# A decoder trunk in float32 on eight cores: the first pieces of x laid out contiguously, a PSUM bank swapped for the gate sums, and two reorderings around the first attention pairs

### Which function is being tuned?

```
def fox_attention(h, w_qkv, w_f, b_f, w_o):      # 16 heads of 64
    q, k, v = jnp.split(h @ w_qkv, 3, axis=-1)
    log_f = jax.nn.log_sigmoid(h @ w_f + b_f)
    cum = jnp.cumsum(log_f, axis=1)
    logits = q_i . k * HEAD_DIM ** -0.5 + (cum[query] - cum[key])      # causal
    return softmax(logits) @ v @ w_o

def reference(x, ...):
    h = x
    for i in range(2):
        h = h + mixers[i](rmsnorm(h, norm_mix[i]))        # fox_attention, pool_mixer
        h = h + jnp.square(relu(rmsnorm(h, norm_mlp[i]) @ w1[i])) @ w2[i]
    return rmsnorm(h, final_norm)
```

### Which lines change?

Four edits. **Layout:** on the host, x is written piece after piece, each piece contiguous with its 128 rows behind one another, where before the pieces were cut out of rows of 1024 columns (4 KB apart). `X_LANDED[n]` says how many columns of the same tile lie before piece n. Sizes, number and order of the transfers stay. **Bank:** the gate's sums go to bank 6 instead of 3; `scores(0)` no longer waits for `ncol_done`, and the sums' matmuls wait for `row_done` instead, since bank 6 held the row that ACT copied before. **Evictions:** four of the eight `logits(1, t)` now stand ahead of the two `probs(0, h)`. **Split:** unit 8, the first of v(1), is split by ACT and DVE one pair sooner.

```
+X_LANDED = [sum(b - a for k2, a, b in X_PIECES[:n] if k2 == k) for n, (k, _, _) in enumerate(X_PIECES)]
...
-        K1_BANK, COL_BANK = 7, 3
+        K1_BANK, COL_BANK = 7, 6
...
-                sp.dma_start(x_stage[k][:, c0:c1], x_t[k][:, c0:c1]).then_inc(x_in[n], 16)
+                piece = x_t[P * (k * T + X_LANDED[n]):P * (k * T + X_LANDED[n] + c1 - c0)]
+                sp.dma_start(x_stage[k][:, c0:c1], piece.rearrange("(p t) -> p t", p=P)).then_inc(x_in[n], 16)
...
             k_part(1, 1)
+            for t in range(NT // 2):
+                logits(1, t)
             probs(0, 0)
             probs(0, 1)
-            for t in range(2):
+            for t in range(NT // 2, NT):
                 logits(1, t)
-            for t in range(2, NT):
-                logits(1, t)
-            split_until(8)
+            split_until(9)
             k_part(2, 0)
...
             shifted(1, 0)
             shifted(1, 1)
-            split_until(8)
+            split_until(9)
             sums(1)
...
                 pe.wait_ge(q_step, 2 * p + 2)
-                if p == 0:
-                    pe.wait_ge(ncol_done, 1)
...
             pe.wait_ge(tri_s, 16)
+            pe.wait_ge(row_done, 1)
             pe.wait_ge(gate_step, 6 + NT - 1)
             pe.matmul(bank(COL_BANK, GT), tri[:, :], gate_a[:, :], start=True, stop=False)
...
-            "x_t": np.ascontiguousarray(x_t),
+            "x_t": np.concatenate([x_t[k][:, c0:c1].ravel() for k, c0, c1 in X_PIECES]),
```

### Where does the old version spend its time?

The page is one execution under the profiler, slowest core; times in us unless marked ns, Lnnn a source line. Parts: engine busy times, 40 slices in busy tenths (PEclk is TensorE's granted clock), DMA queues, the critical chain, the costliest instruction groups (busy, mean ns, idle before and its releaser), DMA issues.

```text
span 504.6 us, 7976 instructions; the slowest of 8 cores (503.0 to 504.6 us)
## 1 busy us (share of the span) xinstructions
PE 491.5 (97%) x3346; PEld 445.7 (88%) x3346; DVE 250.4 (50%) x350; ACT 243.1 (48%) x424; POOL 19.3 (4%) x30
## 2 busy tenths in 40 slices
PE   7999999999999999999999999999999999999994
PEld 4999887889998888889999999999999888888883
DVE  2972376672106678567110212111126777898873
ACT  4945568560236655663122100000025688998741
POOL 0000000000000000000000300000000000000000
PEclk9999999999999999999999999999999999999997
DMA  7921611220013122030399999898976699999931
GB/s 196 326 83 53 204 43 49 77 84 1 0 40 133 45 77 84 1 121 6 97 305 347 337 316 344 284 310 268 277 250 206 188 309 322 342 345 314 340 132 43
DMA packets 27427, 92.08 MB, mean 182 GB/s; under 512 B 3584, under 2 KB 5120, under 8 KB 27392
## 3 DMA queue, kind: packets, MB, share of 16 engines
q1 hardware_dynamic: 27248, 91.56, 56.2%
q10 hardware_dynamic: 144, 0.02, 0.0%
HBM read 91.04 MB, written 0.52 MB: 181 GB/s over the span
## 4 chain that ended last, share of the span: by engine, by line
PE 92%; DVE 2%; ACT 2%; DMA 2%; issue 1%; SPq 0%; POOL 0%; ACTq 0%
PE acc L1411 12%; PE acc L1347 12%; PE acc L1154 6%; PE acc L1155 5%; PE acc L1156 5%; PE acc L1134 4%; PE acc L1135 4%; PE acc L1136 4%; PE acc L1213 3%; PE acc L1322 3%; PE acc L1442 3%; PE acc L1477 3%; PE acc L1475 3%; PE acc L1444 3%; PE acc L1443 3%; PE acc L1476 3%
## 5 line engine op out<-in xcount | busy, mean ns | idle before, releaser
L791 DVE TENSOR_TENSOR w_lob<-w_rawb,w_hib 128x1024 fp32r<-128x1024 f32 x66 | 76.4, 1218 | 5.8 <-ACT w_hib L532 5.6
L532 ACT ACTIVATE w_hib<-w_rawb 128x1024 fp32r<-128x1024 f32 x66 | 64.7, 1048 | 2.3 <-DMA w_rawb<-in_weights 2.1
L1347 PE MATMUL acc<-mlp_in,w_rawb 128*128 128x144 f32 x512 | 63.0, 286 | 0.0
L1411 PE MATMUL acc<-hidden,w_rawb 128*128 128x144 f32 x512 | 63.0, 286 | 0.0
L1411 PEld LDWEIGHTS acc<-hidden,w_rawb 128*128 128x128 f32 x512 | 62.8, 190 | 0.0
L1347 PEld LDWEIGHTS acc<-mlp_in,w_rawb 128*128 128x128 f32 x512 | 62.9, 190 | 0.0
L613 ACT ACTIVATE logit<-acc,neg_decay_cols,key_scale 128x144 f32<-128x144 f32 x128 | 48.1, 485 | 18.9 <-PE acc L1213 18.8
L1134 PE MATMUL acc<-w_parts_a,x_gain_parts 128*128 128x384 f32 (+1 forms) x128 | 39.9, 312 | 0.5 <-DVE w_parts_a L791 0.5
L1135 PE MATMUL acc<-w_parts_a,x_gain_parts 128*128 128x384 f32 (+1 forms) x128 | 39.5, 309 | 0.0
L1136 PE MATMUL acc<-w_parts_a,x_gain_parts 128*128 128x384 f32 (+1 forms) x128 | 39.5, 308 | 0.0
L985 DVE TENSOR_TENSOR hidden<-act_sb 128x288 f32<-128x288 f32 x16 | 9.1, 572 | 53.1 <-ACT act_sb L692 53.1
(11 more groups left out here) (204 smaller groups left out, 972.3 us busy)
## 6 DMA issues: line engine op xcount, KB each, us to landing
w_rawb<-in_weights SPq DMA_DIRECT2D x138, 512.0 KB, 8.0
w_rawa<-in_weights SPq DMA_DIRECT2D x19, 512.0 KB, 4.6
x_stage<-in_x_t SPq DMA_DIRECT2D x6, 512.0 KB, 10.2
w_vg_raw<-in_w_vg SPq DMA_DIRECT2D x8, 200.0 KB, 8.8
x_stage<-in_x_t SPq DMA_DIRECT2D x3, 256.0 KB, 8.3
residual<-in_x_own SPq DMA_DIRECT2D x1, 576.0 KB, 3.7
w_rawk<-in_weights SPq DMA_DIRECT2D x1, 512.0 KB, 14.1
w_rawq<-in_weights SPq DMA_DIRECT2D x1, 512.0 KB, 3.3
```

The costliest lines, as they stand in the source:

```text
L532: act.activation(hi[:, :], raw[:, :], ACT.Copy).then_inc(w_hi, 1)
L791: dve.tensor_tensor(lo[:, :], raw[:, :], hi[:, :].bitcast(F32), ALU.subtract).then_inc(w_lo, 1)
L1347: mm = pe.matmul(bank(2 * (i % 3) + half, QN), slot_of(u)[0][:, k * P:(k + 1) * P], h_t[:, k * QN:(k + 1) * QN], start=(k == 0), stop=(k = ...
L1411: mm = pe.matmul(bank(DN0_BANKS[j % 2], QN), slot_of(u)[0][:, kk * P:(kk + 1) * P], hid[:, k * QN:(k + 1) * QN], start=(k == 0), stop=(k = ...
```

### How long did it take before?

| what | value |
|---|---|
| median of 3 runs | 505.97 us (505.67 to 524.81) |
| the profiled execution, its own time | 506.41 us |
| its span, slowest core (core 6) | 504.6 us |
| spans of the eight cores | 503.0 to 504.6 us |
| PE busy | 491.5 us, 97% of the span |
| DVE busy | 250.4 us, 50% |
| ACT busy | 243.1 us, 48% |
| moved by DMA | 92.08 MB, 182 GB/s over the span |

### What did the forecast say?

PE's long queue was taken as the bound, its short early waits as the gain: 0.43 + 1.04 + 0.54 = 2.0 us, plus 0.3 for layout, so 505.97 - 2.0 - 0.3 = 503.7 us; range 502.2 to 504.9.

### What happened to the run time?

The edit saved 0.56% of the run time.

| | kernel before | changed kernel |
|---|---|---|
| median | 505.95 us | 503.17 us |
| ratio | | 0.9944, 95% interval 0.9934 to 0.9954 |
| profiled execution's spans, eight cores | 503.0 to 504.6 us | 500.1 to 500.8 us |

A gain of 2.8 us, 0.56%, where 2.3 was forecast; 503.17 lies in the stated range. By the bound of 2% it counts as no change, and the interval says that it is a real one. The slowest core of the profiled execution is now core 5, and its rows are shown where nothing else is said.

A forecast was written before the change was run, and what follows sets the result against it.

The forecast's parts named there:

- the bound of 2%: Whole kernel: 2%, 10 us, is about what a measurement can tell from no change; within it 0.98, faster 0.01, slower 0.01.
- What bounds the kernel: PE's queue with few short waits, all before 113.4 us; a microsecond gained before then should stay to the end.
- Bank: Ahead of pair 0's scores: PE no longer waits for `ncol`; gain 0.43 us, at most 0.5, at least 0.
- Evictions: PE's third and fourth bursts of pair 1 stop waiting for ACT; gain 1.04 us, lower bound 0.77.
- The late DVE: Pair 1's masking after the later exponentials: DVE 0.8 us late, hidden by a margin of 1.1 us at unit 7's split.
- Split: PE's wait ahead of v(1) disappears because one split is done earlier; gain 0.54 us, margin 0.8.
- Layout: Start, x pieces made contiguous: gain taken as 0.3 us, between 1.6 us gain and a loss of the same order.
- the prediction's own sign: PE's L1268 on the latest core: near 11 us the layout ends the slow stretch, near 13 nothing, beyond 15 slower.
- the first rival: Start: contiguous x ends the slow DMA stretch, all cores start like core 0; span 501.0, median 502.8 us; chance 20%.
- The second: One of PE's three waits is only moved, nearest at unit 7's split; gain 0.8 to 1.6, about 504.7 us; chance 13%.
- The slower layout: Start: contiguous pieces of x land later and delay PE's L1268; 508.2 us if they take half as long again; chance 3%.
- the idle bank: The bank or the order does nothing, something unnamed holding the waits; gain under 0.8 us, 505.4 us; chance 4%.

### Why was the prediction right, and where it was not?

*What bounds the kernel.* That PE's short waits are what can be gained, and that a gain before 113 us stays: 2.16 us by v(1), 2.1 at the end, on eight cores. The list of waits also had 1.5 us for a constant at the very start and 0.4 us in tile 0, which the prediction did not name; the first stands in both kernels.

*Bank.* 0.43 forecast, 0.43 in the trace, 0.4 to 0.5 when undone. Right in cause and size.

*Evictions.* 1.04 forecast, 1.16 in the trace, 1.1 when undone. The mechanism was right. The sum took the 0.17 us of idle time ahead of the third burst, but that burst now starts 0.32 us behind the start of the projection's last product, and before it was 0.56. That is 0.24 us gained instead of 0.17, over half of the difference.

*The late DVE.* Forecast 0.8 us late with 1.1 us of cover at unit 7. From tile 1, the masking stood at 84.19 - 13.06 = 71.13 before and stands at 82.84 - 11.18 = 71.66 now: 0.5 us late, with 1.34 of cover. Right in kind, and a little pessimistic.

*Split.* 0.54 forecast, 0.57 in the trace, about 0.5 when undone; margin 0.67 where 0.8 was reckoned. One sentence of this step was wrong: "nothing of PE waits for it until pair 2's scores near 93". PE's sum of pair 0 waits for q(2), since it goes into its bank, at 88.93. The cover of 2.6 us hid the error here, and the kernel with all evictions first shows it as 1.6 us of PE's waiting.

*Layout.* The term was mis-sized: 0.3 forecast, 0.35 to 0.5 on a core and 0.5 to 0.7 on the slowest of eight measured. It is most of what the kernel gained beyond the forecast, 2.8 us against 2.3. The step that failed is the reading of the earlier trace rows, that the contiguous `w_vg` was "per KB no quicker", so the stall belonged to the start. Half of that is true: between 3 and 7 us every layout moves 173 to 188 GB/s. But between 7 and 9 us the old layout moves 202 to 216 and the contiguous one 285 to 295. The piece of `w_vg` issued among pieces of x was no independent witness. It landed after 6.2 us on average over the cores before and after 5.8 with the new layout, which did not touch it; the 256 KB pieces themselves went from 7.1 to 6.2. The kernel with only the layout has 5.7 and 6.0, the changed one with the old layout 6.3 and 7.1: the two go together, whatever the other edits are. The number of packets is the same before and after (27427), as the prediction had it.

*The rivals.* By the prediction's own sign, L1268 on the latest core near 11 us, the first rival came true in the profile: 11.48, and spans up to 500.8 where it had 501.0 and the forecast 502.3. In the median it did not come in full: 503.17 lies between its 502.8 and the forecast's 503.7, a little nearer to the rival. Its mechanism was half right: between 3 and 7 us nothing changed, and the gain came in the last 2 us of the slow stretch. The second did not come about. The kernel with all evictions first takes its delay to 4.1 us and loses 2.8, what the cover of 1.34 us leaves over, so the place was the right one to watch. The slower layout and the idle bank fell.

What stays open is why 256 KB cut out of 4 KB rows are slower than 256 KB in one stretch when each row's part is 2 KB either way. Padding the rows raised the rate over half of the way, and no run here separates the memory's side from the queue's. One clue is the engines' busy share between 7 and 9 us, mean of eight cores: 0.83 in both kernels with the old layout, 0.97 with padded rows, 0.94 to 1.00 where all pieces are contiguous. So the old layout's low rate is in good part time in which engines stood idle.

### What carries over to other kernels?

Where one engine is busy 97% of the time, list its few waits, take each place's time relative to a common event of the same core, and a change of tenths of a microsecond can be forecast and checked one term at a time: three edits were reckoned at 2.0 us and gave 2.1. The time to landing of a transfer that runs among others is a poor witness for its own layout: that of `w_vg` fell by 0.4 us when only the layout of x was changed. When work is moved ahead of other work on a helper engine, count every wait of the bound engine that hangs on that helper, also those for a reused bank, and not only the next use of its result. With eight cores it is the latest start that counts, so what evens out the cores' starts can be worth more on the kernel than on a core.

### What did the runs show of the hardware?

In the first microseconds, 3 to 7 us, the 16 DMA engines of a core were 0.87 to 0.98 busy (means of eight cores) but moved only 173 to 188 GB/s, whatever the layout. Right after it, at 7 to 9 us, they moved 285 to 295 GB/s with contiguous pieces of x (275 to 285 where `w_vg` came from the second queue), 259 with rows 4352 bytes apart and 202 to 216 with rows 4096 bytes apart. All eight cores load at once in these first microseconds; whether that is the cause, no run shows. Issuing one or two of the transfers from a second queue raised the rate of that stretch to 204 to 208 GB/s, and PE's first product of tile 1 came no sooner on average (10.81 to 11.30 us against 11.00).
